# The router fed with turned sums ahead of the layer norm, the norm folded into its weights and logits

## The chip, the cores and the metric

The kernel runs on one core of a Trainium2 chip. The metric is device time in microseconds (us) of one execution. TensorE (PE in the profile, PEld for its weight loads), VectorE (DVE), ScalarE (ACT), GpSimd (POOL) and SyncE (SP) work from queues of their own and wait for one another on semaphores.

## What is computed

A decoder of four layers on 256 tokens of width 1024, all in float32. Each layer is a token mixer (gated DeltaNet, differential attention, gMLP, and gated DeltaNet again), a residual and layer norm, and then a mixture of 16 experts of which each token takes two. The router's weights are the same in all layers.

```python
h = layer_norm(DN_ALPHA * h + y, ln_mix_g[i], ln_mix_b[i])   # after the mixer
# grouped_moe, on t = h
scores = sigmoid(t @ w_router)                  # 16 experts
sel = scores + router_bias
best = argmax(sum of the two best sel in each group of 4)
top_idx = two best experts of group best; top_w = their scores, made to sum to 1
out = sum over the two experts of top_w * ((silu(t @ w1) * (t @ w3)) @ w2)
h = layer_norm(DN_ALPHA * h + out, ln_ffn_g[i], ln_ffn_b[i])
```

## The kernel before

The 256 tokens are two token tiles (`tt` = 0 and 1) of 128 partitions, `H` [128, 2, 1024]. The 1024 features are eight chunks (`k`) of 128. `HT` holds the activations turned, features on the partitions. Each engine's program is written out by hand in its order; there is no scheduler. PSUM has eight banks; the function `plan` gives each use of a bank a turn (`turns.take`), `fill` waits until the bank is free, `done` marks it filled, `emptied` frees it, and `wait_data` and `wait_copy` wait for either. Weights come through six ring slots and four more pieces of memory, loaded by SyncE as soon as a slot is free. One piece is part of `work` and is loaded after the last block of the mixer's output projection, one is half in `HT` and is loaded when the router's products (`rtq`) are done.

The end of a mixer is `heads_out` (`gmlp` for the third layer). TensorE makes four blocks of 128x512, called `y`: for each token tile two halves `nh`. In gMLP the order is the half outside and the token tile inside. VectorE's `add_mixed` adds each block to `H` and takes statistics; after the second of a token tile it aggregates them, ScalarE takes the square root (`ln_rstd`), VectorE refines the inverse (`root`), and `normalise` writes (H - mean) / deviation to `XH` in two halves.

Then, in the kernel before, `ht_chunks` turns `XH` on TensorE, and ScalarE and VectorE bring the eight chunks to `HT` with the norm's weight and shift as factor and addend for each partition. The router's eight products `rtq` put four chunks each beside one another in the columns of the array; ScalarE copies them to `logitT`, TensorE adds the four groups and turns them back (`fold`, bank `rt`), ScalarE takes Exp. VectorE's `route` then makes the decision of some 20 small operations, up to the mask of the two experts (`mask_ready`) and the gates. TensorE counts ranks from the mask, VectorE's `rank` and `experts` make selection matrices, and TensorE gathers the tokens of the first pair of experts out of `XH` (L2128) and begins their products (L2141).

In the DeltaNet layers the mixer starts with 24 convolution tiles (`conv`, six weight units `u` of four tiles `c`), each eight products L1788 on TensorE, then ScalarE and VectorE; after tile 7 come the products for the rates and after tile 11 their fold; VectorE works on the rates in `rates` after tile 13.

## Time and profile before

| | |
|---|---|
| median of 3 runs | 1846.61 us (1845.67 to 1847.07) |
| span of the profiled execution, first to last instruction | 1837.5 us |
| own time of the profiled execution | not listed |
| TensorE products busy | 1689.5 us, 92% of the span |
| VectorE busy | 659.4 us, 36% |
| ScalarE busy | 455.8 us, 25% |
| GpSimd busy | 164.8 us, 9% |
| mean granted clock of TensorE | 0.970 |
| bytes moved | 521.87 MB, mean 284 GB/s |

TensorE has most of the time, so what matters is the stretches in which it is not at full work, and what ends them. A record of one product in float32 is half an instruction: each instruction is two records (transposes are one).

### The profile page before, as it was taken

How to read it: one execution, taken by the hardware profiler on the slowest of the kernel's cores; microseconds unless marked ns; L12 is line 12 of the kernel's file. 1: busy time of each engine (PE TensorE's matmuls, PEld its weight loads, DVE VectorE, ACT ScalarE, POOL GpSimd, SP SyncE). 2: the span in 40 equal slices, each digit the busy share in tenths (PEclk: the TensorE clock that was granted, in tenths of full speed). 3: DMA queues.
4: the chain of work that ended last, by engine and by line, in shares of the span. 5: the costliest groups of instructions: out<-in, count | busy, mean ns of one | idle time of the engine just before them, and what ended most of it. 6: DMA issues, size and time to landing. Idle time of an engine off the chain costs nothing.

```text
span 1837.5 us, 24352 instructions
## 1 busy us (share of the span) xinstructions
PE 1689.5 (92%) x9130; PEld 873.0 (48%) x9130; DVE 659.4 (36%) x1397; ACT 455.8 (25%) x900; POOL 164.8 (9%) x129
## 2 busy tenths in 40 slices
PE   8998989998898779889999997899989998799996
PEld 7867643332584443333344544333348767433322
DVE  3443553221305562322222216322244445552223
ACT  1674312111204122111211101211123935111111
POOL 1013120000300100000030010000030131100000
PEclk9998989999999889999999998999999999999999
DMA  9631159999963379679983627899994420599996
GB/s 333 241 121 48 70 227 418 421 422 422 390 235 138 114 304 421 247 322 423 408 293 137 251 92 306 341 421 423 422 392 152 180 93 29 224 370 422 421 422 247
DMA packets 107163, 521.87 MB, mean 284 GB/s; under 512 B 10819, under 2 KB 19060, under 8 KB 65788
## 3 DMA queue, kind: packets, MB, share of 16 engines
q1 hardware_dynamic: 93680, 497.05, 67.5%
q10 hardware_dynamic: 11020, 14.07, 2.3%
q0 software_dynamic: 2304, 8.39, 1.2%
q8 instruction: 130, 2.13, 0.5%
q14 instruction: 29, 0.24, 0.0%
HBM read 510.03 MB, written 9.45 MB: 283 GB/s over the span
## 4 chain that ended last, share of the span: by engine, by line
PE 77%; DMA 9%; DVE 7%; ACT 3%; issue 2%; SPq 2%; DVEq 0%; ACTq 0%
PE bank L2141 19%; PE bank L1788 12%; PE bank L1796 11%; DMA ring<-in_e_w 9%; PE bank L2185 7%; PE bank L2218 5%; PE bank L1821 5%; PE bank L2101 3%; PE bank L1906 2%; SPq L552 2%; PE bank L2128 1%; DVE work L1631 1%; PE bank L2149 1%; PE bank L2229 1%; PE bank L2157 1%
## 5 line engine op out<-in xcount | busy, mean ns | idle before, releaser
L2141 PE MATMUL bank<-ring,work 128*64 128x512 f32 x1152 | 257.3, 594 | 11.9 <-DMA ring<-in_e_w 9.2
L1631 DVE TENSOR_TENSOR work<-bank,work 64x512 f32<-64x512 f32 x64 | 68.0, 1063 | 510.1 <-ACT work L1039 509.9
L1788 PE MATMUL bank<-HT,ring 128*128 128x256 f32 x1024 | 229.7, 384 | 0.0
L2185 PE MATMUL bank<-ring,work 128*64 128x512 f32 x896 | 207.3, 598 | 15.4 <-DMA ring<-in_e_w 7.7
L1788 PEld LDWEIGHTS bank<-HT,ring 128*128 128x128 f32 x1024 | 197.0, 193 | 36.6 <-issue 10.4
L1796 PE MATMUL bank<-ring,HT 128*128 128x512 f32 x448 | 196.4, 597 | 0.0
L2141 PEld LDWEIGHTS bank<-ring,work 128*64 128x64 f32 x1152 | 82.0, 137 | 170.3 <-issue 152.9
L1039 ACT ACTIVATE work<-bank 64x512 f32<-64x512 f32 x64 | 37.7, 589 | 426.2 <-PE bank L2141 426.2
L1796 PEld LDWEIGHTS bank<-ring,HT 128*128 128x128 f32 x448 | 84.7, 192 | 101.8 <-issue 101.8
L2218 PE MATMUL bank<-work 128*128 128x512 f32 x256 | 119.7, 611 | 5.2 <-DVE H L1654 5.2
L2185 PEld LDWEIGHTS bank<-ring,work 128*64 128x64 f32 x896 | 60.2, 136 | 127.0 <-issue 108.1
L2141 PE MATMUL bank<-work 128*64 128x512 f32 x384 | 115.8, 595 | 0.0
L647 POOL TENSOR_SCALAR gB<-gB 128x1024 f32<-128x1024 f32 x7 | 20.4, 2915 | 1027.6 <-DMA bB<-in_ln_ffn_b 708.0
L1262 DVE SCALAR_TENSOR_TENSOR work<-bank,convcols,work 128x255 f32<-128x255 f32 x144 | 69.2, 481 | 102.3 <-ACT work L840 98.8
L1065 ACT ACTIVATE work<-bank 64x512 f32<-64x512 f32 x128 | 75.7, 592 | 112.4 <-PE bank L2185 111.6
L2141 PE MATMUL bank<-early_slot,work 128*64 128x512 f32 x384 | 86.8, 594 | 0.3 <-DMA early_slot<-in_e_w 0.3
L1821 PE MATMUL bank<-ring,work 128*128 128x512 f32 x192 | 84.3, 597 | 0.0
L2218 PEld LDWEIGHTS bank<-work 128*128 128x128 f32 x256 | 46.9, 192 | 76.6 <-issue 69.4
L1582 DVE TENSOR_TENSOR H<-bank,H 128x512 f32<-128x512 f32 x112 | 70.1, 684 | 6.2 <-PE bank L2218 5.2
L1032 ACT ACTIVATE work<-bank 128x256 f32<-128x256 f32 x64 | 24.6, 384 | 179.2 <-PE bank L2149 179.1
L2141 PEld LDWEIGHTS bank<-work 128*64 128x64 f32 x384 | 34.8, 137 | 67.1 <-issue 66.3
L2141 PE MATMUL bank<-HT,work 128*64 128x512 f32 x128 | 57.5, 592 | 0.0
(321 smaller groups left out, 1786.7 us busy)
## 6 DMA issues: line engine op xcount, KB each, us to landing
ring<-in_e_w SPq DMA_DIRECT2D x144, 1024.0 KB, 16.2
ring<-in_e_w SPq DMA_DIRECT2D x56, 2048.0 KB, 18.0
early_slot<-in_e_w SPq DMA_DIRECT2D x48, 1024.0 KB, 15.5
work<-in_e_w SPq DMA_DIRECT2D x48, 1024.0 KB, 15.4
ring<-in_a_w_in SPq DMA_DIRECT2D x15, 2048.0 KB, 19.6
HT<-in_e_w SPq DMA_DIRECT2D x16, 1024.0 KB, 18.1
work<-in_e_w SPq DMA_DIRECT2D x8, 2048.0 KB, 13.7
ring<-in_c_w_in SPq DMA_DIRECT2D x8, 2048.0 KB, 25.3
```

The costliest lines, as they stand in the source:

```text
L1039: a(sil[j][CAP:, :], bank[b][0:CAP, :], ACT.Silu).then_inc(silu_h, 1)
L1065: ins = a(y_[CAP * j:CAP * (j + 1), nh * 512:(nh + 1) * 512], bank[b][nh * CAP:(nh + 1) * CAP, :], ACT.Copy)
L1262: ins = v.scalar_tensor_tensor(dst[:, back:SEQ], ps[:, 0:SEQ - back], convcols[:, j, col:col + 1], dst[:, back:SEQ], ALU.mult, ALU.add)
L1582: v.tensor_tensor(part(b), bank[b][:, :], part(b), ALU.add).then_inc(drained[b], 1)
L1631: v.tensor_tensor(by_m(h_[j]), bank[b][CAP:, :], sil[j][CAP:, :], ALU.mult).then_inc(drained[b], 1)
L1788: ins = mm(dst[:, 0:SEQ], wt[:, k, n * P:(n + 1) * P], HT[:, k, :], start=k == 0, stop=k == KC - 1)
L1796: ins = mm(dst[:, :], HT[:, k, tt * P:(tt + 1) * P], wt[:, k, :], start=k == 0, stop=k == KC - 1)
L1821: ins = mm(ps[:, :], turned(h, tt), wts[nh][:, h, :], start=h == 0, stop=h == HEADS - 1)
L2101: ins = mm(pss[tt][:, :], uT[:, k, tt * P:(tt + 1) * P], wts[k // 8][:, k % 8, :], start=k == 0, stop=k == 15)
L2141: ins = mm(bank[b][lo:lo + CAP, :], x[:, k, :], wt[k], start=k == 0, stop=k == KC - 1, skip_group_check=True)
L2185: ins = mm(bank[b][nh * CAP:(nh + 1) * CAP, :], h[:, m, :], w2[m][:, nh * 512:(nh + 1) * 512], start=m == 0, stop=m == 3, skip_group_check ...
L2218: mm(bank[b][:, :], selgT[:, tt * P:(tt + 1) * P], y_[:, nh * 512:(nh + 1) * 512], start=tt not in onto_h, stop=True, skip_group_check=tt ...
```

## The change

The router no longer reads the turned normalised rows but the turned sums H (residual plus mixer, ahead of the norm). With weight g, shift b, mean m and inverse deviation r, the logits are r * (H @ (g w)) - r * m * sum(g w) + sum(b w). The mean over features of H is itself linear, so the weights w' = g w - sum(g w) / 1024 take weight and mean, and the logits are r * (H @ w') + sum(b w).

- `route_weights` (VectorE): two products of the router's weights with the columns of g and b (`mixcols`). `route_sums` (TensorE): sums over the 128 partitions with a matrix of ones. `centre_weights` (VectorE): sums over the chunks and subtracts. In DeltaNet these stand after tile 13, after unit 3 and after tile 17; in attention after the six `flip` copies and ahead of the first logits; in gMLP ahead of the statistics, after the first unit and after the first two statistics.
- `turn_sums`: eight transposes of a token tile of H. Those of tile 0 stand between the last two blocks of the output projection (in gMLP four products into the last block), those of tile 1 between the router's products of tile 0 and of tile 1. The turned sums leave PSUM by plain copies of 128x512: three on ScalarE (`sums_turned`, ahead of the second square root), the last on VectorE.
- The router's products are 16 of 128 columns, eight for each token tile, in place of eight of 256. VectorE copies them to `logitT`, multiplies the folded logits by r and adds the shift; ScalarE takes Exp.
- `normalise` of token tile 1 is split: the first half ahead of the decision, the second behind the gates. GpSimd and TensorE's gather wait for it. `ht_chunks` for the odd phases is gone, with its eight copies and sixteen transposes.
- At the start eight more transposes of [8, 128] for `mixcols`; the router's weights are loaded in the other order of rows.

```diff
-        for k in range(KC):
-            turns.take(k, "ht", 2 * i + 1, k)
+        for tt in range(TT):
+            for g in range(2):
+                turns.take(2 * tt + g, "zt", i, tt, g)
         if with_moe:
-            turns.take(2, "rtq", i)
-            turns.take(0, "rt", i)
+            turns.take(4, "rtq", i)
+            turns.take(5, "rt", i)
...
+        w_route, w_raw = wr[:, :, 0:E], wr[:, :, E:]
+        mixcols = sb("mixcols", [P, KC, 2 * DEPTH])
+        wsum = sb("wsum", [P, 2, E])
...
+        w_shift = spread[:, :, :].rearrange("p a b -> p (a b)").rearrange("p (k e) -> p k e", k=KC)
...
-            small.append((wr[:, :, 0:E], w["w_router"].rearrange("(p k) n -> p k n", p=P)))
+            small.append((w_raw, w["w_router"].rearrange("(k p) n -> p k n", p=P)))
...
+            def sums_turned(i, tt, g):
+
+                emptied(a(HT[:, 4 * g:4 * g + 4, tt * P:(tt + 1) * P], wide(wait_data(act, "zt", i, tt, g)[:, :]), ACT.Copy), "zt", i, tt, g)
+
+            def ln_rstd(parts=1, turned=None):
 
                 nonlocal rsq
                 ahead(ACT.Sqrt)
                 for n in range(parts):
+                    if n and turned is not None:
+                        for tt, g in ((0, 0), (0, 1), (1, 0)):
+                            sums_turned(turned, tt, g)
...
-                emptied(a(logitT, wait_data(act, "rtq", i)[:, 0:SEQ], ACT.Copy), "rtq", i)
-                emptied(a(rt[:, 0, :], wait_data(act, "rt", i)[:, 0:TT * E], ACT.Exp, scale=-1.0), "rt", i)
+                wait_copy(act, "rt", i)
+                a(rt[:, 0, :], rt[:, 0, :], ACT.Exp, scale=-1.0).then_inc(logit_exp, 1)
...
-                ln_rstd(TT)
-                if 2 * i + 1 != last_phase:
-                    ht_chunks(2 * i + 1)
+                ln_rstd(TT, i)
...
                         if nh:
                             aggregate((tt,), 2)
+                            if tt:
+                                emptied(v.tensor_copy(HT[:, 4:8, P:], wide(wait_data(dve, "zt", i, 1, 1)[:, :])), "zt", i, 1, 1)
                             root((tt,))
-                            normalise(2 * i + 1, tt)
+                            if tt == 0:
+                                normalise(2 * i + 1, 0)
...
+            def route_weights(i):
+
+                dve.wait_ge(params_in, N_PARAMS)
+                v.tensor_tensor(w_route, w_raw, mixcols[:, :, i].unsqueeze(2).to_broadcast([P, KC, E]), ALU.mult).then_inc(w_scaled, 1)
+                v.tensor_tensor(w_shift, w_raw, mixcols[:, :, DEPTH + i].unsqueeze(2).to_broadcast([P, KC, E]), ALU.mult).then_inc(w_scaled, 1)
+
+            def centre_weights(i):
+
+                ps = wait_data(dve, "wsum", i)
+                emptied(v.tensor_reduce(wsum[:, :, :], ps[:, 0:SEQ].rearrange("p (s k e) -> p s e k", s=2, k=KC), AX, ALU.add), "wsum", i)
+                wait_copy(dve, "wsum", i)
+                v.scalar_tensor_tensor(w_route, wsum[:, 0, :].unsqueeze(1).to_broadcast([P, KC, E]), -1.0 / D, w_route, ALU.mult, ALU.add).then_inc(w_centred, 1)
...
                     if c == 13:
                         rates()
+                        route_weights(i)
+                    if c == 17:
+                        centre_weights(i)
...
+                emptied(v.tensor_copy(logitT, wait_data(dve, "rtq", i)[:, 0:SEQ]), "rtq", i)
+                ps = wait_data(dve, "rt", i)
+                for tt in range(TT):
+                    es = slice(tt * E, (tt + 1) * E)
+                    ins = v.scalar_tensor_tensor(rt[:, 0, es], ps[:, es], rs[:, 3, tt:tt + 1], wsum[:, 1, :], ALU.mult, ALU.add)
+                    if tt == 0:
+                        own.then(ins)
+                emptied(ins, "rt", i)
                 wait_copy(dve, "rt", i)
+                own.wait()
+                normalise(2 * i + 1, 1, (0,))
                 R = [rt[:, n, :] for n in range(8)]
                 V3 = lambda n: rt[:, n, :].rearrange("p (t e) -> p t e", t=TT)
+                dve.wait_ge(logit_exp, i + 1)
...
                 own.link(v.tensor_tensor(gates, V3(5), rs[:, 2, :].unsqueeze(2).to_broadcast([P, TT, E]), ALU.mult))
+                normalise(2 * i + 1, 1, (1,))
...
-                if 2 * i + 1 != last_phase:
-                    ht_chunks(2 * i + 1)
...
+            def turn_sums(i, tt):
+
+                for g in range(2):
+                    ps = fill("zt", i, tt, g)
+                    wait_copy(pe, "y", i, tt, g)
+                    for k in range(4 * g, 4 * g + 4):
+                        ins = tr(ps[:, (k % 4) * P:(k % 4 + 1) * P], H[:, tt, k * P:(k + 1) * P], ident)
+                    done(ins, "zt", i, tt, g)
+
+            def route_sums(i):
+
+                pe.wait_ge(w_scaled, 2 * i + 2)
+                ps = fill("wsum", i)
+                mm(ps[:, 0:P], ones[:, :], w_route, start=True, stop=True)
+                done(mm(ps[:, P:SEQ], ones[:, :], w_shift, start=True, stop=True), "wsum", i)
...
+                            if (tt, nh, h) == (1, 1, 0):
+                                turn_sums(i, 0)
...
+                    if u == 3:
+                        route_sums(i)
...
+                route_sums(i)
...
+                    if u == 4:
+                        route_sums(i)
...
+                            if (tt, nh, k) == (1, 1, 4):
+                                turn_sums(i, 0)
...
-                for k in range(KC):
-                    wait_copy(pe, "ht", 2 * i + 1, k)
-                    q = slice(2 * E * (k % 4), 2 * E * (k % 4 + 1))
-                    ins = mm(ps[q, 0:SEQ], wr[:, k, :], HT[:, k, :], start=k < 4, stop=k >= 4, skip_group_check=True)
+                pe.wait_ge(w_centred, i + 1)
+                for tt in range(TT):
+                    if tt:
+                        turn_sums(i, 1)
+                    for k in range(KC):
+                        if k % 4 == 0:
+                            wait_copy(pe, "zt", i, tt, k // 4)
+                        q = slice(2 * E * (k % 4), 2 * E * (k % 4 + 1))
+                        ts = slice(tt * P, (tt + 1) * P)
+                        ins = mm(ps[q, ts], wr[:, k, :], HT[:, k, ts], start=k < 4, stop=k >= 4, skip_group_check=True)
...
+                tr(ps[:, 8 * k:8 * k + 8], mixrows[:, k * P:(k + 1) * P], ident[0:2 * DEPTH, 0:2 * DEPTH])
```

TensorE at the end of layer 0's mixer; L1821 is the output projection, L1805 and L1779 are transposes, L2109 the router's products, L2114 the fold, L2120 the first ranks. Before:

```order
L1821 MATMUL bank<-ring,work 128x512 x12
L1805 MATMUL bank<-consts_sb,work 128x128 x8
L1821 MATMUL bank<-ring,work 128x512 x20
L1779 MATMUL bank<-consts_sb,work 128x128 x16
L2109 MATMUL bank<-HT,wr 32x256 x8
L2114 MATMUL bank<-consts_sb,work 128x16 x2
L2120 MATMUL bank<-work,consts_sb 128x32
```

And now, with L1886 for the projection, L1868 and L1836 for transposes, L2187 for the router's products:

```order
L1886 MATMUL bank<-ring,work 128x512 x12
L1868 MATMUL bank<-consts_sb,work 128x128 x8
L1886 MATMUL bank<-ring,work 128x512 x12
L1836 MATMUL bank<-consts_sb,H 128x128 x8
L1886 MATMUL bank<-ring,work 128x512 x8
L2187 MATMUL bank<-HT,wr 32x128 x8
L1836 MATMUL bank<-consts_sb,H 128x128 x8
L2187 MATMUL bank<-HT,wr 32x128 x8
```

Eight transposes moved in ahead of the last block of the projection, and the other eight stand between the two halves of the router's products.

VectorE from the last statistics of layer 0's mixer to the start of the decision (L1463 before). Before, with L1139 to L1143 the inverse root, L1159 the normalisation and L1116 the copies to HT:

```order
L1129 BN_AGGR mv<-stats 128x2
L1139 RECIPROCAL rs<-rs 128x1
L1141 SCALAR_TENSOR_TENSOR rs<-mv,rs 128x1
L1142 SCALAR_TENSOR_TENSOR rs<-rs 128x1
L1143 SCALAR_TENSOR_TENSOR rs<-rs 128x1
L1159 TENSOR_SCALAR work<-H,mv,rs 128x512 x2
L1116 TENSOR_SCALAR HT<-bank,lncols 128x256 x4
L1463 TENSOR_SCALAR work<-work 128x32
```

And now, where L1232 is the copy of turned sums, L1500 that of the router's products, L1504 scales the logits and L1514 begins the decision:

```order
L1145 BN_AGGR mv<-stats 128x2
L1232 COPY HT<-bank 128x4x128
L1155 RECIPROCAL rs<-rs 128x1
L1157 SCALAR_TENSOR_TENSOR rs<-mv,rs 128x1
L1158 SCALAR_TENSOR_TENSOR rs<-rs 128x1
L1159 SCALAR_TENSOR_TENSOR rs<-rs 128x1
L1500 COPY work<-bank 128x256
L1504 SCALAR_TENSOR_TENSOR work<-bank,rs,wsum 128x16 x2
L1175 TENSOR_SCALAR work<-H,mv,rs 128x512
L1514 TENSOR_SCALAR work<-work 128x32
```

One copy stands ahead of the inverse root, and the four copies with weight and shift are replaced by one of the products; one half of the normalisation has moved from here to behind the decision.

TensorE in the convolution phase of layer 0, around tile 15; L1851 are the tiles' products. Now:

```order
L1905 MATMUL bank<-consts_sb,work 128x16 x2
L1851 MATMUL bank<-HT,ring 128x256 x32
L1843 MATMUL bank<-wr,ones 128x128
L1844 MATMUL bank<-spread,ones 128x128
L1851 MATMUL bank<-HT,ring 128x256 x8
```

The two rows with ones are new; they stand between the tiles 15 and 16 and wait for VectorE's two products, which in VectorE's row stand behind the rates (L1254 before, L1286 now):

```order
L1285 TENSOR_SCALAR abr<-abr 128x16
L1286 TENSOR_TENSOR abr<-abr,gsc 128x16
L1240 TENSOR_TENSOR wr<-wr,mixcols 128x8x16
L1241 TENSOR_TENSOR spread<-wr,mixcols 128x128
L1294 SCALAR_TENSOR_TENSOR work<-bank,convcols,work 128x255
```

The rows of wr and spread are new there, and the convolution's operations of tile 14 follow behind them.

## Rows read from the trace of the kernel before

**Rows 1.** Chain that ended last, around layer 0: start, us, what

```profile
224.69 17.18 PE bank L1821 x40
257.80 6.20 PE bank L2128 x32
```

**Rows 2.** Waits, whole run: us in total, times, longest us

```profile
PE bank L2120 <- DVE work L1486: 16.8, 4, 4.2
```

**Rows 3.** Timeline, layer 0, after the last product: start, us, instruction, [idle before]

```profile
241.89 0.69 DVE L1208 TENSOR_TENSOR H<-bank,H 128x512 f32<-128x512 f32 x1 [5.45 <-PE bank L1821]
243.92 0.16 DVE L1139 RECIPROCAL rs<-rs 128x1 f32<-128x1 f32 x1 [0.36 <-ACT rs L795]
244.70 1.40 DVE L1159 TENSOR_SCALAR work<-H,mv,rs 128x512 f32<-128x512 f32 x2
247.22 1.94 PE L2109 MATMUL bank<-HT,wr 128*32 128x256 f32 x16
247.81 1.28 ACT L783 ACT_TABLE_LOAD   x1
249.34 0.38 ACT L1021 ACTIVATE work<-bank 128x256 f32<-128x256 f32 x1
249.87 0.59 PE L2114 MATMUL bank<-consts_sb,work 128*128 128x16 f32 x4 [0.71 <-ACT work L1021]
250.72 0.18 DVE L1463 TENSOR_SCALAR work<-work 128x32 f32<-128x32 f32 x1 [2.77 <-ACT work L1022]
```

**Rows 4.** Timeline, layer 0, routing decision on VectorE

```profile
251.55 0.29 DVE L1473 TENSOR_TENSOR work<-work 128x128 f32<-128x128 f32 x1
254.32 0.19 DVE L1486 SCALAR_TENSOR_TENSOR work<-work 128x32 f32<-128x32 f32 x1
255.19 0.19 DVE L1491 TENSOR_TENSOR placed<-work,rs 128x32 f32<-128x32 f32 x1
256.56 0.19 DVE L1497 TENSOR_TENSOR placed<-bank,work 128x32 f32<-128x32 f32 x1 [1.17 <-PE bank L2122]
```

**Rows 5.** Timeline, layer 0, TensorE, transposes inside the output projection

```profile
217.64 6.17 PE L1821 MATMUL bank<-ring,work 128*128 128x512 f32 x14
223.65 1.04 PE L1805 MATMUL bank<-consts_sb,work 128*128 128x128 f32 x8
224.52 1.02 PE L1821 MATMUL bank<-ring,work 128*128 128x512 f32 x2
```

**Rows 6.** Timelines of TensorE, layer 0, rates and 128-column products

```profile
42.60 0.56 PEld L1831 LDWEIGHTS bank<-HT,wab 128*16 128x16 f32 x16 [0.65 <-issue]
...
113.57 1.95 PE L1873 MATMUL bank<-consts_sb,abr 128*128 128x128 f32 x16
```

**Rows 7.** Single source lines: ns min/median/max, first and last start

```profile
L1238 DVE COPY work<-bank x6: 690/692/692, 211.5 to 1568.6; 128x512 f32<-128x512 f32 x6
...
L1113 DVE COPY HT<-bank x8: 412/415/425, 7.0 to 9.3; 128x256 f32<-128x256 f32 x8
...
L1159 DVE TENSOR_SCALAR work<-H,mv,rs x16: 739/745/1327, 231.1 to 1589.3; 128x512 f32<-128x512 f32 x16
```

**Rows 8.** Timelines, layer 0, convolution tiles 12 to 16, last rate instruction

```profile
57.87 17.51 PE L1788 MATMUL bank<-HT,ring 128*128 128x256 f32 x80
...
71.97 0.17 DVE L1254 TENSOR_TENSOR abr<-abr,gsc 128x16 f32<-128x16 f32 x1
```

**Rows 9.** Timeline, layer 1, TensorE's first attention logits

```profile
552.23 0.50 PE L2026 MATMUL bank<-work 64*128 64x128 f32 x4 [0.67 <-ACT work L959]
```

**Rows 10.** Windows: us, busy by engine (instructions), PEclk, DMA share, GB/s

```profile
11.00:17.00 6.00, 6.00 (x16) 4.81 (x16) 0.76 (x5) 0.00 (x0) 3.08 (x2) 1.00 1.28 245
17.00:23.00 6.00, 6.00 (x30) 5.28 (x29) 1.60 (x4) 3.49 (x4) 0.00 (x0) 1.00 1.08 359
...
257.00:258.00 1.00, 0.20 (x1) 0.20 (x2) 1.00 (x7) 0.00 (x0) 0.00 (x0) 0.50 0.05 16
262.00:263.00 1.00, 1.00 (x8) 1.00 (x7) 0.97 (x2) 0.00 (x0) 0.69 (x2) 0.61 1.00 401
```

More of the change, by code:

```diff
@@ L114, in plan @@
             turns.take(1, "ab", i)
+            turns.take(1, "wsum", i)
             for u in range(6):
@@ L158, in plan @@
                 unit(win[:, u * 512:(u + 1) * 512].rearrange("(k p) n -> p k n", p=P), ("v", i, TT - 1, nh))
+            turns.take(6, "wsum", i)
             for g in range(2):
@@ L174, in plan @@
             win, wout = w["c_w_in"][j], w["c_w_out"][j]
+            turns.take(0, "wsum", i)
             for u in (4, 5, 6, 7, 0, 1, 2, 3):
@@ L442, in trunk @@
         mask_ready = sem("mask_ready")
+        w_scaled = sem("w_scaled")
+        w_centred = sem("w_centred")
+        logit_exp = sem("logit_exp")
         sel_ready = sem("sel_ready")
@@ L1147, in rstd, with normalise @@
                 root((0, 1))
-            def normalise(phase, tt):
-                for kh in range(2):
+            def normalise(phase, tt, halves=(0, 1)):
+                for kh in halves:
                     dst = src = H[:, tt, kh * 512:(kh + 1) * 512]
@@ L1431, in gmlp @@
             def gmlp(i, j):
+                route_weights(i)
                 for b in range(4):
@@ L1435, in gmlp @@
                         block_stats(v_, tt, b)
+                    if b == 0:
+                        centre_weights(i)
                 dve.wait_ge(cpar_in, 48)
@@ L1770, in ht_chunks @@
                     return
-                src = XH if phase % 2 else H
                 pss = [fill("ht", phase, k) for k in range(KC)]
                 for tt in range(TT):
-                    if phase == 0:
-                        pe.wait_ge(x_ready[tt], 16)
+                    pe.wait_ge(x_ready[tt], 16)
                     for k in range(KC):
-                        if phase and k % 4 == 0:
-                            pe.wait_ge(xhat_ready, 6 * (phase // 2) + 2 * tt + k // 4 + 1)
-                        ins = tr(pss[k][:, tt * P:(tt + 1) * P], src[:, tt, k * P:(k + 1) * P], ident)
+                        ins = tr(pss[k][:, tt * P:(tt + 1) * P], H[:, tt, k * P:(k + 1) * P], ident)
                         if tt == TT - 1:
                             done(ins, "ht", phase, k)
+            def turn_sums(i, tt):
[10 more added lines that the diff above has]
+                done(mm(ps[:, P:SEQ], ones[:, :], w_shift, start=True, stop=True), "wsum", i)
             def rows(dst, wt, n, phase=None):
@@ L2191, in experts @@
                 ready = (E // 2 + 1) * i
+                pe.wait_ge(xhat_ready, 6 * i + 4)
                 pe.wait_ge(sel_ready, ready + 1)
```

12 lines of the change are left out of this document (6 added, 6 removed).

## The prediction

> **What bounds the kernel now.** I read the chain that ended last first, because TensorE is busy for 92% of the span and only that chain says which gaps count. Around layer 0 it runs through the output projection until 224.69 + 17.18 = 241.87 us and picks up on TensorE again at 257.80 us, with the gather of the experts' inputs [rows 1]. Between them lie 15.93 us in which TensorE only does small pieces, and the layers 1 to 3 have the same stretch. The list of waits says the same: the longest wait of TensorE by line is the one for the routing decision, 4.2 us in each of the four layers [rows 2]. So the change is read in this stretch, which I call the bridge, and then in whatever it adds to TensorE outside it.
>
> The timeline of the bridge in layer 0 [rows 3, 4]: VectorE adds the last block to H at 241.89, statistics and the inverse root end when the normalisation of the second token tile starts at 244.70 (two halves, 1.40 us), then transposes, evacuation with the norm's weight and shift, and the router's products from 247.22 for 1.94 us. ScalarE loads the table for Exp only then (247.81, 1.28 us), copies the logits at 249.34, TensorE folds them at 249.87, and the decision begins at 250.72. From the last product to that is 250.72 - 241.87 = 8.85 us. The decision ends with the mask at 254.51 and the gates at 255.38; the ranks are read at 256.56.
>
> **What else could set the end.** The weights of the experts stream for most of a layer, but in the microsecond from 257 the DMA share is 0.05 [rows 10]: all free slots are full, and the stream waits for TensorE to start. An earlier start of the experts therefore frees slots earlier, and I take the whole layer to move with it.
>
> **The new bridge, step by step.** Time runs from the end of the last product of the output projection, call it T.
> - TensorE first does the router's products of tile 0 (8 of 32x128). Four of them lie in the four column groups of the array and run together: 8 products of the rates, of the same build, take 0.56 us of weight loads [rows 6]. The old ones took 1.94 us, but those waited for their chunks one by one [rows 3]. I take 0.65, with 1.6 as upper bound.
> - Then 8 transposes of tile 1, 1.04 us [rows 5]: T + 1.70. Its second four need the add, which ends near T + 0.7 and hides behind the products.
> - VectorE, done with the statistics by then, copies four blocks of 128x512 out of PSUM, 0.69 us [rows 7]: T + 2.44 with a hand-over of 0.05.
> - The inverse root is 244.70 - 243.92 = 0.78 us [rows 3]: T + 3.25. The products of tile 1 (another 0.3 to 0.8 us) hide behind it.
> - The copy of the summed products, 128x256, 0.42 us [rows 7]: T + 3.70.
> - Hand-over to TensorE 249.87 - 249.72 = 0.15, fold 0.59 [rows 3]: T + 4.44.
> - Two operations that put deviation and shift on the logits, at the 0.19 of a 128x32 one [rows 4], with gaps 0.44: T + 4.88.
> - Half of the normalisation of tile 1 stands ahead of the decision, 0.75 us [rows 7]; Exp on ScalarE runs beside it. The decision starts at T + 5.65.
>
> The other half of the normalisation stands behind the gates. They end at 255.38, VectorE waits until 256.56 anyway in layer 0 [rows 4], so 0.75 us fit; cost nothing, and at most 0.4 where that gap is shorter. Exp needs its table by T + 4.9. The load can start when the second root on ScalarE is done, about T + 2.3, and takes 1.28 us by the row [rows 3], so it is ready at T + 3.6 and hidden. The Trainium skill, "ScalarE: Activation LUTs", section "What ACT_TABLE_LOAD costs", adds a drain of about 1.38 us to such a switch. By its price the table is ready near T + 5.0, Exp ends near T + 5.2, which still lies under the half normalisation; the sum is the same by both.
>
> What is moved into the output projection: the 8 transposes of tile 0 now stand between its last two blocks. The same is to be seen before, where 8 transposes stand between products: the last product starts at 223.22, the next at 224.52 instead of at 223.65 [rows 5], so 0.87 us. Then the bridge up to the decision is 0.87 + 5.65 = 6.52 instead of 8.85 us: **2.33 us less**. Nothing behind the decision changes its length. Four layers: **-9.3 us**.
>
> **What is added outside the bridge.** Each layer scales the router's weights on VectorE (two 128x128 operations), sums them over the features on TensorE (two products of 128x128) and centres them on VectorE (two operations).
> - TensorE's two products: 16 records of that kind take 1.95 us [rows 6], these are 4, 0.47 us. In the layers 0, 2 and 3 TensorE is without a gap at that place, so they are paid: 1.4 us. In layer 1 they stand ahead of the logits, where TensorE idles 0.67 us for ScalarE [rows 9]: 0.1 us.
> - In the layers 0 and 3 they also wait. They stand after convolution tile 15, which by [rows 8] (five tiles in 17.51 us) ends at 57.87 + 4 x 3.46 = 71.7 us. VectorE scales the weights only behind the rates, whose last instruction ends at 72.14 [rows 8]; two operations of 0.29 [rows 4] make it 72.7. TensorE stands still for **1.0 us**, and everything behind it in its queue moves by as much: 2.0 us for both layers. Bounds: 0 if VectorE were early, 1.5.
> - Two centring operations on VectorE fall into its waits there; nothing.
> - At the start 8 more small transposes stand ahead of the first convolution. TensorE does 16 records in the six microseconds from 11 us and 30 in the next six [rows 10]: it is held up by the first weights, which arrive under a full DMA, by about 3 us. One microsecond more ahead of that is covered; if not, it costs 1.0.
> - SyncE's queue: the load into the last slot waits for the last product (0.87 later), that into HT for the router's products (now about T + 3.1, some 3 us earlier). Both are done before the stream pauses at 257.
>
> Sum: -9.3 + 1.4 + 0.1 + 2.0 = **-5.8 us**. The profiled execution has a span of 1837.5 us, and its own time is not given; the median of the timed runs is 1846.6, 9.1 us more, which I leave as it is. 1846.6 - 5.8 = **1840.8 us**.
>
> **The rivals.**
> - *A, as above*: 1840.8, chance 0.60. Its own range, from the bounds (products of the router 0.65 to 1.6, stall 0 to 1.5, start 0 to 1): 1838 to 1844.
> - *B, more than that.* If the stall of 1.0 us does not come, and TensorE, now without long pauses in the first half of the bridge, does the gather faster. At half clock from 257.80 until within the microsecond from 262 (mean 0.61) [rows 1, 10], the gather takes 6.20 us; two more microseconds at full clock are worth 1 us. That in four layers and 2.0 us of stalls: 1834.8. Chance 0.12. Against it: the pause for the decision becomes longer, not shorter.
> - *C, the small pieces on TensorE don't overlap.* The products of tile 0 cost 1.6 us and delay the transposes behind them, those of tile 1 end after the inverse root by 0.3, and the start costs 1.0: 4 x 1.25 + 1.0 = 6 back, 1846.6, no change. Chance 0.15, with what lies between it and A.
> - *D, slower: the clock.* TensorE ran at 0.50 in the microsecond from 257 and returned to full clock within the one from 262, 4 to 5 us after the gather began [rows 10]. TensorE now rests from about T + 4.4 until the mask at T + 9.4, 5.0 us instead of 4.2 [rows 2]. If that makes the clock return later, into the first expert's products, each microsecond later costs 0.5. Three microseconds later in each layer, 6 us in all, take the gain away; five make it 1851. Chance 0.05. The rows speak against it: already after 4.2 us the whole gather starts at half clock, and it can't start lower. The Trainium skill, "TensorE: Matmul & The Clock Gate", section "What's actually happening", has only these two levels, and sustained activity bringing the upper one back. By that rule the return depends on the gather's own activity, which is the same as before, so it gives A; a chance shift of the return can move single layers by half a microsecond either way.
> - *E, hidden by the weights.* If the DMA stream sets the end of the layers 0, 2 and 3 from a start that doesn't move, their 7.0 us are lost while the additions in front stay: +1.2, 1847.8, no change. Chance 0.08. Against it stands the pause of the DMA at 257 [rows 10].
>
> **How the numbers follow.** 0.2% of 1846.6 is 3.7 us, about what a measurement of this kernel can tell from no change. Faster is below 1842.9: B and nine tenths of A, less a little for D's neighbours, 0.66. Slower is above 1850.3: D, 0.05. The rest, 0.29, is no change. The range for 8 in 10 leaves out D, half of E and the low end of B: 1836.5 to 1847.
>
> **What the changed profile would show.** The bridge of layer 0 from last product to gather 15.93 - 2.33 - 0.87 = 12.7 us, with the decision starting 5.65 us after the last product; the new transposes 0.87 us between the last two blocks; an idle time of TensorE of about 1 us ahead of the weight sums in the layers 0 and 3, named as waiting for VectorE; 0.47 us for the sums; DMA still pausing ahead of the experts; TensorE's wait for the mask near 5 us. The forecast is wrong if the router's products of tile 0 take over 1.2 us, if the DMA no longer pauses, or if the gather is longer than 7 us.

## The result, and the profile after

The changed kernel took 1833.16 us (median of 4 runs, 1826.68 to 1836.82), the kernel before 1846.73 (4 runs, 1845.67 to 1847.07): ratio 0.9929, 95% interval 0.9907 to 0.9951. That is faster, as forecast, but 7.6 us below the predicted 1840.8 and under the range, which began at 1836.5. Three of the four runs of before are those of the table ahead of the prediction, and all four lie high and close together: over 59 later runs beside the experiments the same kernel lay between 1837.7 and 1849.5, median 1842.5, and 7 of the 59 reached 1845.67. Why this set lies high isn't shown. Where the text below says "the time of before", it is the one of the same set of runs, about 1842.5.

The page of the changed kernel, which answers to the table of before:

```profile
span 1824.8 us, 24555 instructions
PE 1685.4 (92%) x9218; PEld 869.8 (48%) x9218; DVE 663.2 (36%) x1414; ACT 453.4 (25%) x892; POOL 163.8 (9%) x128
```

This execution took 1826.68 us, so 1.9 us lie around its span. The chain that ended last, around layer 0, which answers to [rows 1] (start, us, what):

```profile
218.77 10.30 PE bank L1886 x24
255.19 13.91 PE bank L2219 x64
```

The bridge of layer 0, from the end of TensorE's last product at 236.82 to the gather at 248.78; it answers to [rows 3, 4]. L1886 are the projection's products, L2187 the router's, L1836 transposes, L2192 the fold:

```profile
234.94 1.88 PE L1886 MATMUL bank<-ring,work 128*128 128x512 f32 x4
236.75 0.65 PE L2187 MATMUL bank<-HT,wr 128*32 128x128 f32 x16
237.32 1.09 PE L1836 MATMUL bank<-consts_sb,H 128*128 128x128 f32 x8
238.45 0.69 DVE L1232 COPY HT<-bank 128x512 f32<-128x512 f32 x1
238.55 0.29 ACT L813 ACTIVATE rs<-mv,epsc 128x1 f32<-128x1 f32 x1
238.66 0.96 PE L2187 MATMUL bank<-HT,wr 128*32 128x128 f32 x16 [0.25 <-ACT HT L800]
238.86 1.28 ACT L794 ACT_TABLE_LOAD   x1
239.06 0.15 DVE L1155 RECIPROCAL rs<-rs 128x1 f32<-128x1 f32 x1
239.63 0.16 DVE L1159 SCALAR_TENSOR_TENSOR rs<-rs 128x1 f32<-128x1 f32 x1
239.83 0.42 DVE L1500 COPY work<-bank 128x256 f32<-128x256 f32 x1
240.40 0.59 PE L2192 MATMUL bank<-consts_sb,work 128*128 128x16 f32 x4 [0.78 <-DVE work L1500]
241.03 0.38 DVE L1504 SCALAR_TENSOR_TENSOR work<-bank,rs,wsum 128x16 f32<-128x16 f32 x2 [0.77 <-PE bank L2192]
241.44 0.74 DVE L1175 TENSOR_SCALAR work<-H,mv,rs 128x512 f32<-128x512 f32 x1
242.10 0.18 DVE L1514 TENSOR_SCALAR work<-work 128x32 f32<-128x32 f32 x1
245.69 0.19 DVE L1537 SCALAR_TENSOR_TENSOR work<-work 128x32 f32<-128x32 f32 x1
246.03 0.61 PE L2198 MATMUL bank<-work,consts_sb 128*128 128x32 f32 x2 [5.04 <-DVE work L1537]
246.79 0.76 DVE L1175 TENSOR_SCALAR work<-H,mv,rs 128x512 f32<-128x512 f32 x1
248.78 6.41 PE L2206 MATMUL bank<-work 128*128 128x128 f32 x32 [1.32 <-issue]
```

The reader is to see three things. The products of tile 0 take 0.65 us as sixteen records; the decision starts at 242.10, 5.28 us after the last product, where 8.85 us passed before; and some VectorE operations begin up to 0.08 us before the record of the one ahead has ended (238.45 + 0.69 = 239.14, next start 239.06; 241.44 + 0.74 = 242.18, next start 242.10). In all the bridge takes 248.78 - 236.82 = 11.96 us; in the four layers 11.96, 11.96, 11.96 and 11.97, where before they were 15.94, 15.59, 15.72 and 15.58 (62.83 in all, now 47.85).

TensorE's waits, whole run (us in total, times, longest), which answer to [rows 2]:

```profile
PE bank L2198 <- DVE work L1537: 20.1, 4, 5.0
PE bank L1843 <- DVE spread L1241: 1.3, 2, 0.7
PE bank L2219 <- issue: 1.6, 1, 1.6
```

The wait for the mask is 5.0 us as forecast. The second line is the new stall, at the weight sums in the layers 0 and 3. The third is a pause that the forecast doesn't have, in the first experts of layer 2; it is taken up below. At the weight sums of layer 0, TensorE:

```profile
71.45 0.49 PE L1843 MATMUL bank<-wr,ones 128*128 128x128 f32 x2 [0.67 <-DVE spread L1241]
71.78 0.39 PE L1844 MATMUL bank<-spread,ones 128*128 128x128 f32 x2
72.00 1.25 PE L1851 MATMUL bank<-HT,ring 128*128 128x256 f32 x5
```

From the start of tile 12 to that of tile 16 it takes 15.28 us, before 13.90: 1.38 us more, stall and sums together (forecast 1.47), in layer 0 and in layer 3 alike.

Windows of the changed kernel, in layer 0 as in [rows 10] and then ahead of the gather of layer 2 (PEclk, DMA share and GB/s are the last three columns):

```profile
11.00:17.00 6.00, 6.00 (x22) 4.92 (x21) 0.89 (x6) 0.00 (x0) 3.13 (x2) 0.72 1.28 245
251.00:252.00 1.00, 1.00 (x7) 1.00 (x6) 0.00 (x0) 0.45 (x1) 0.51 (x1) 0.50 0.06 25
1104.00:1108.00 4.00, 1.43 (x6) 1.35 (x6) 3.62 (x19) 0.00 (x0) 0.00 (x0) 0.50 1.01 422
```

In layer 0 the weights' stream still pauses during the gather (0.06), and the first convolution starts at 11.20 us, before at 11.15. In layer 2 the stream doesn't pause ahead of the gather (1.01), and it didn't before either (1.02 from 1118 to 1122 us); [rows 10] had read layer 0 only.

The third wait above, TensorE in layer 2, the second expert of the first pair:

```profile
1121.83 7.09 PE L2219 MATMUL bank<-ring,work 128*64 128x512 f32 x32 [1.56 <-issue]
```

The traces of e1, e3, e11, e7 and e9, which are described below, have it with 1.5 to 1.7 us at the same products, e6 with 0.8 us after its longer bridge, e10 and the kernel before not at all. So in this layer the earlier start isn't passed on in full. The profile names no releaser. In the trace a conditional branch of TensorE stands ahead of these products (L2368); it lasts 5.8 us here and 0.3 us in layer 2 of before. It lasts 0.3 us in e10 too, where the DMA share is as high, so a full stream alone doesn't explain it; what holds the branch isn't shown.

### The profile page after: what moved, and what is told of

It is laid out like the page before. It is cut to its first block, busy times and chain, and to the rows that moved or that the text cites. A ratio compares the mean times of both kernels' runs of the same rounds, so it can differ in the third digit from the quotient of the medians.

```text
span 1824.8 us, 24555 instructions
## 1 busy us (share of the span) xinstructions
PE 1685.4 (92%) x9218; PEld 869.8 (48%) x9218; DVE 663.2 (36%) x1414; ACT 453.4 (25%) x892; POOL 163.8 (9%) x128
## 4 chain that ended last, share of the span: by engine, by line
PE 76%; DMA 9%; DVE 8%; issue 2%; ACT 2%; SPq 2%; DVEq 0%; ACTq 0%; POOL 0%
PE bank L2219 20%; PE bank L1851 12%; PE bank L1859 11%; DMA ring<-in_e_w 9%; PE bank L2263 7%; PE bank L1886 5%; PE bank L2297 4%; PE bank L2173 3%; PE bank L1973 2%; SPq L563 2%; PE bank L2206 1%; DVE work L1683 1%; PE bank L2227 1%; PE bank L2308 1%; PE bank L2235 1%
## 5 line engine op out<-in xcount | busy, mean ns | idle before, releaser
L2219 PE MATMUL bank<-ring,work 128*64 128x512 f32 x1152 | 257.3, 595 | 13.6 <-DMA ring<-in_e_w 9.4
L1851 PE MATMUL bank<-HT,ring 128*128 128x256 f32 x1024 | 229.6, 383 | 0.0
L1851 PEld LDWEIGHTS bank<-HT,ring 128*128 128x128 f32 x1024 | 196.4, 193 | 36.4 <-issue 10.4
L2297 PE MATMUL bank<-work 128*128 128x512 f32 x256 | 118.0, 604 | 5.2 <-DVE H L1706 5.2
L1886 PE MATMUL bank<-ring,work 128*128 128x512 f32 x192 | 84.7, 597 | 0.0
L2297 PEld LDWEIGHTS bank<-work 128*128 128x128 f32 x256 | 46.3, 189 | 75.8 <-issue 68.6
## 6 DMA issues: line engine op xcount, KB each, us to landing
work<-in_e_w SPq DMA_DIRECT2D x8, 2048.0 KB, 13.6
```

The costliest lines, as they stand in the source:

```text
L1851: ins = mm(dst[:, 0:SEQ], wt[:, k, n * P:(n + 1) * P], HT[:, k, :], start=k == 0, stop=k == KC - 1)
L1886: ins = mm(ps[:, :], turned(h, tt), wts[nh][:, h, :], start=h == 0, stop=h == HEADS - 1)
L2219: ins = mm(bank[b][lo:lo + CAP, :], x[:, k, :], wt[k], start=k == 0, stop=k == KC - 1, skip_group_check=True)
L2297: mm(bank[b][:, :], selgT[:, tt * P:(tt + 1) * P], y_[:, nh * 512:(nh + 1) * 512], start=tt not in onto_h, stop=True, skip_group_check=tt ...
```

## The experiments

Ratios are to the kernel before on the same chip, with 95% intervals. The mean granted clock is that over the runs, not only the profiled one. e1 to e4 ran on one chip, e5 to e8 on a second, e9 to e11 on a third, so across these groups the ratios compare better than the medians.

| run | median us | ratio | clock | bridges, us |
|---|---|---|---|---|
| before (59 runs) | 1842.5 | 1 | 0.967 | 62.8 |
| e8 before again | 1843.8 | 1.0003 (0.9990 to 1.0016) | 0.966 | 62.9 |
| e1 change again | 1831.9 | 0.9935 (0.9919 to 0.9951) | 0.970 | 47.9 |
| e2 preparation alone | 1843.6 | 1.0005 (0.9993 to 1.0017) | 0.969 | 62.3 |
| e4 start transposes alone | 1843.3 | 1.0005 (0.9991 to 1.0019) | 0.966 | 63.1 |
| e5 twelve of them | 1844.4 | 1.0008 (0.9994 to 1.0023) | 0.967 | 63.0 |
| e6 whole norm first | 1835.3 | 0.9955 (0.9938 to 0.9972) | 0.968 | 50.7 |
| e3 sums one unit later | 1829.9 | 0.9920 (0.9900 to 0.9939) | 0.971 | 47.9 |
| e11 the same again | 1830.6 | 0.9937 (0.9923 to 0.9951) | 0.970 | 47.9 |
| e7 transposes behind | 1832.3 | 0.9946 (0.9929 to 0.9963) | 0.969 | 48.4 |
| e9 e3 and e7 together | 1831.7 | 0.9939 (0.9926 to 0.9952) | 0.969 | 48.5 |
| e10 prepared once (part of the computation left out) | 1821.9 | 0.9887 (0.9873 to 0.9901) | 0.971 | 47.9 |

**The change again, e1.** No edit.

> The changed kernel once more, for a second profile and more times. Its four runs so far spread from 1826.7 to 1836.8 us where the kernel before spreads over 1.4 us. Theory P (placement and clock): the kernel before pays about 6 us in the DeltaNet inverse of layer 0, where TensorE waits 2.3 us for its own instructions at 152 us and the clock then falls to half; the changed kernel, whose profiled run had no such wait, avoids it in some executions or in all. P expects a bridge of 11.97 us in all four layers again (that is fixed), and the spread to come from the granted clock in the inverses of layers 0 and 3 (140 to 210 us and 1490 to 1545 us). Rival R (bridge alone): the profiled run was lucky elsewhere, and the gain that stays is the bridge's, 4 x 2.9 = 11.5 us less 2 to 3.5 us for the additions, 8 to 9.5 us, 1837 to 1839 us.

Measured 1831.90 against 1842.31 of before, 10.4 us less by the medians; the ratio gives 12.0 us and its interval 9.0 to 14.9 us. The four bridges are 11.97, 11.96, 11.97 and 11.97 us: the bridge is a fixed gain, and what varies is elsewhere.

**The preparation alone, e2.** The kernel before with the scaled, summed and centred router weights, which it doesn't use, and with the start transposes:

```diff
+                    if u == 3:
+                        route_sums(i)
...
+                        route_weights(i)
+                    if c == 17:
+                        centre_weights(i)
```

> The kernel before with the weight preparation alone (scaling, sums, centring, the extra transposes at the start), the bridge untouched; the prepared weights are not used. Forecast's terms: two stalls of 0.7 us (as measured after), sums of 0.4 us in three layers, so +2.6 us, 1849.3 us. Theory P expects this kernel to lose the 2.3 us wait for instructions at 152 us, because the added instructions shift all that follow, and to run about 6 us faster there, so about 1843 us, 3 to 4 us below the kernel before. Rival R expects +2 to +3.5 us.

The time rose by 0.9 us by the ratio and 1.3 us by the medians (-1.3 to +3.1 us). The gaps in its trace are those of the changed kernel, 3.2 us in all, just above the interval. So the preparation as a whole costs something between nothing and these 3 us, not more; what takes back part of the gaps isn't shown.

**Later sums, e3 and e11.**

```diff
-                    if u == 3:
+                    if u == 4:
                         route_sums(i)
...
-                    if c == 17:
+                    if c == 21:
                         centre_weights(i)
```

> The changed kernel with the weight sums one unit (four convolution tiles) later in the DeltaNet layers, and the centring four tiles later. By the stall measured, 0.67 us in each of the layers 0 and 3, this gains 1.3 us if time in front of the inverse passes through; if the inverse's clock depends on when it begins, the sum can differ by several us either way, and the profile shows it between 140 and 210 us.

> The changed kernel with the weight sums one unit later, the same as before under this name, beside the other two on one chip. By the steps 1.3 us under the changed kernel (1830.6); the earlier run of it gave 1829.85. The bridges stay at 11.97 us, the idle time of TensorE ahead of the sums in the layers 0 and 3 is under 0.05 us.

The wait of L1843 for VectorE is gone in both. TensorE in layer 0 of e11:

```profile
88.21 1.02 PE L1919 MATMUL bank<-work,ones 128*128 128x512 f32 x2
89.07 0.38 PE L1843 MATMUL bank<-wr,ones 128*128 128x128 f32 x2
89.29 0.39 PE L1844 MATMUL bank<-spread,ones 128*128 128x128 f32 x2
```

The sums follow on the product ahead of them with no idle time in brackets. From the start of tile 12 to that of tile 20 it takes 31.59 us, against 32.53 in the changed kernel and 31.14 before, in both DeltaNet layers. So the sums by themselves cost 0.45 us and the stall 0.94 us, more than the 0.67 us in brackets, and the later place gains 1.9 us in the trace where 1.3 were expected. The times are 2.0 and 1.3 us below e1, but the ratio of e11 (0.9937) isn't below that of e1 (0.9935), and the intervals overlap: the gain is shown in the trace, and by the times only suggested.

**The start transposes, e4 and e5.** Eight, and then twelve, small transposes at the start of the kernel before, without anything else of the change:

```diff
+                tr(ps[:, 8 * k:8 * k + 8], mixrows[:, k * P:(k + 1) * P], ident[0:2 * DEPTH, 0:2 * DEPTH])
```

> The kernel before with nothing but the eight extra small transposes at the start, whose time is covered by the wait for the first weights (the convolution started 0.05 us later after the change). Sixteen more instructions stand ahead of everything on TensorE. Theory P: the wait for instructions at 152 us (2.3 us) moves to another place or vanishes, and with it up to 6 us: 1840 to 1847 us, the profile showing where. Rival R: no change, 1846.6 within 0.7 us, the wait at the same place.

> The kernel before with twelve small transposes at the start instead of eight (four are done twice), so that as many products stand ahead of the inverse of layer 0 as in the kernel with the weight preparation alone. In the kernel before TensorE's wait for its own instructions came after 134 records of L1906, with eight transposes more after 126. Theory P: the place in the program decides; here it stands after 122 records or, as in the preparation alone, is gone, and if it is gone the end of layer 0's mixer comes some 5 us earlier (236 to 237 us instead of 241.8). Rival T (time): the wait comes from weights and instructions sharing the DMA at that time, 2 us earlier than in the kernel with the preparation; it stays, after record 122, and nothing is gained.

These were made because the inverse of layer 0 (L1906, 640 records of tiny products) had a pause in the first trace that was absent in the changed kernel. TensorE in before, in e8 and in e4:

```profile
154.25 1.65 PE L1906 MATMUL bank<-HT 64*64 64x64 f32 x25 [2.29 <-issue]
```

```profile
151.65 1.02 PE L1906 MATMUL bank<-HT 64*64 64x64 f32 x26 [1.54 <-issue]
```

```profile
154.05 0.27 PE L1906 MATMUL bank<-HT,work 64*64 64x64 f32 x2 [2.65 <-issue]
```

In before and e8 it stands after 134 records of L1906, in e4, with eight transposes more ahead, after 126. With twelve (e5) there is none, and still the time of e5 isn't below that of before (1.0008, 0.9994 to 1.0023). So the pause depends on the place in the program, and its absence is worth 1.1 us at most by this interval: it isn't what made the changed kernel better than forecast. That theory falls. The eight transposes of e4 cost nothing that its times can show (-1.7 to +3.5 us).

**Before again, e8.** No edit.

> The kernel before again, for a second profile. Its runs of the first call lie between 1837.7 and 1849.5 us. Theory P: the wait for instructions at 152 us is at the same record (after 134) again, the four bridges are 15.6 to 16.1 us again, and what differs between executions is the granted clock in the small products of the mixers and in the tails of the experts.

Its layer 0 up to the end of the mixer took 234.18 us and that of the first profile 241.86, the same program. The window from 144 to 176 us, in before and in e8, shows the greater part of it:

```profile
144.00:176.00 32.00, 26.58 (x439) 23.50 (x439) 10.51 (x26) 9.80 (x25) 11.20 (x16) 0.79 0.18 68
```

```profile
144.00:176.00 32.00, 27.09 (x542) 24.72 (x544) 14.60 (x32) 13.31 (x35) 11.09 (x15) 0.95 0.18 69
```

In the same 32 us TensorE did 439 records at a mean granted clock of 0.79, or 542 at 0.95. The whole inverse took 48.8 us in before and 44.6 in e8, 4.2 of the 7.7 us; the rest lies ahead of it and behind it. A single pair of profiles can't be subtracted in such a stretch; the bridges can, because they repeat.

**The whole norm ahead of the decision, e6.**

```diff
-                normalise(2 * i + 1, 1, (0,))
+                normalise(2 * i + 1, 1)
...
-                normalise(2 * i + 1, 1, (1,))
```

> The changed kernel with both halves of token tile 1's normalisation ahead of the decision. If VectorE's queue is what the bridge waits for, each bridge grows by the 0.66 to 0.75 us of one half, from 11.97 to 12.6 or 12.7 us, and the time by 2.6 to 3.0 us over the changed kernel. If the second half was not hidden where it stood, the bridge grows by less.

The bridges grew to 12.68, 12.68, 12.67 and 12.68 us, 0.71 each and 2.8 together; the time is 3.4 us above e1 by the medians, with overlapping intervals of the ratios, and 3.0 us above e7, which ran beside it. VectorE:

```profile
241.25 0.38 DVE L1504 SCALAR_TENSOR_TENSOR work<-bank,rs,wsum 128x16 f32<-128x16 f32 x2 [0.77 <-PE bank L2191]
241.66 1.39 DVE L1175 TENSOR_SCALAR work<-H,mv,rs 128x512 f32<-128x512 f32 x2
242.97 0.17 DVE L1514 TENSOR_SCALAR work<-work 128x32 f32<-128x32 f32 x1
```

The second half is paid in full ahead of the decision and hidden behind the gates. So VectorE's queue sets this part of the bridge.

**The first transposes behind the last product, e7 and e9.** Those of tile 0 no longer stand inside the projection; e9 has the later sums of e3 as well.

```diff
-                            if (tt, nh, h) == (1, 1, 0):
-                                turn_sums(i, 0)
...
+                turn_sums(i, 0)
+                turn_sums(i, 1)
                 for tt in range(TT):
-                    if tt:
-                        turn_sums(i, 1)
```

> The changed kernel with the transposes of tile 0 behind the last product, ahead of those of tile 1, and all router products behind both. The output projection loses its 0.87 us in each layer (3.5 us). The bridge grows, because three copies of ScalarE now stand one behind another ahead of the second root: by 0.4 to 0.9 us each (1.6 to 3.6 us). Sum 0 to 2 us faster than the changed kernel if the forecast's reading of the insertion (paid in full on TensorE) is right; slower by up to 1 us if the bridge grows by more.

> The changed kernel with both edits that the runs before suggest: the weight sums one unit later in the DeltaNet layers, and the eight transposes of token tile 0 behind the last product in place of ahead of it. By the sum of the steps read so far: the stall of 0.67 us goes in two layers (-1.3), the transposes' insertion of 0.88 us goes in four layers and the bridge gets 0.14 us longer (-2.9), so the bridge is 12.11 us and the time 4.2 us below the changed kernel, about 1827.7 on the base of 1831.9. Rival, that the transposes cost nothing where they stood, because the time that they take is idle time of the stream of weights given back later: 1830.5, as the one with later sums alone.

TensorE in layer 0 of e7:

```profile
234.48 1.45 PE L1884 MATMUL bank<-ring,work 128*128 128x512 f32 x3
235.77 1.91 PE L1836 MATMUL bank<-consts_sb,H 128*128 128x128 f32 x16
237.61 1.28 PE L2183 MATMUL bank<-HT,wr 128*32 128x128 f32 x32
```

Sixteen transposes and all the products end at 238.89, 3.0 us after the last product; VectorE needs the time anyway for the add, the statistics, the copy and the root. The bridges are 12.10 to 12.12 us, 0.14 longer, and the 0.88 us of the insertion are gone, a gain of 2.9 us on paper. Neither run has it: e7 is 0.4 us above e1, e9 1.2 and 1.9 above e11 and e3. Part of where it went is to be seen behind layer 1's bridge. From that gather to the last product of layer 2 it takes 452.6 us in both, against 449.5, 449.7, 449.6 and 449.6 in the changed kernel, e1, e3 and e11, although 0.88 us of transposes are out of this stretch. A difference of 3.5 us lies in sixteen records, the last products of an extra pass of the experts (gB) and the products behind it (L2297). TensorE in the changed kernel, in e7, and in e2, the kernel before with the preparation alone:

```profile
722.25 1.99 PE L2392 MATMUL bank<-gB,work 64*128 64x512 f32 x8 [0.70 <-ACT gB L1067]
726.82 3.70 PE L2297 MATMUL bank<-work 128*128 128x512 f32 x8 [2.59 <-DVE H L1706]
```

```profile
721.41 3.78 PE L2388 MATMUL bank<-gB,work 64*128 64x512 f32 x8 [0.70 <-ACT gB L1067]
727.78 5.40 PE L2293 MATMUL bank<-work 128*128 128x512 f32 x8 [2.59 <-DVE H L1706]
```

```profile
730.31 3.79 PE L2357 MATMUL bank<-gB,work 64*128 64x512 f32 x8 [0.70 <-ACT gB L1058]
736.68 5.40 PE L2262 MATMUL bank<-work 128*128 128x512 f32 x8 [2.59 <-DVE H L1685]
```

The same products cost 1.8 and 1.7 us more, in e9 (3.79 and 5.40 us) as in e7. The windows tell it as clock, in the changed kernel and then in e9:

```profile
718.00:722.00 4.00, 3.40 (x16) 0.59 (x16) 0.00 (x0) 0.50 (x2) 0.00 (x0) 0.57 1.02 426
722.00:726.00 4.00, 1.99 (x8) 0.69 (x8) 1.72 (x3) 0.19 (x1) 0.00 (x0) 1.00 0.59 248
```

```profile
720.00:724.00 4.00, 3.19 (x18) 0.78 (x20) 0.00 (x0) 0.65 (x2) 0.00 (x0) 0.61 1.02 424
724.00:728.00 4.00, 3.51 (x8) 0.91 (x8) 0.44 (x1) 0.00 (x0) 0.00 (x0) 0.54 0.73 303
```

After the sparse start of the pass the clock falls in both kernels; in the changed one it is back (1.00) when the eight products of L2392 begin, in e9 it is not (0.54). Whether this follows from the edit isn't shown. Both kernels with the edit have it and the changed kernel, e1, e3 and e11 don't; but e2 has the same two durations without the edit, and its stretch there is as long (452.3 us), and e5 and e6 have the second of them (5.40 us).

**Prepared once, e10.** The preparation runs in layer 0 only; the layers 1 to 3 route by the weights of layer 0, so part of the computation is changed.

```diff
             def route_weights(i):
+                if i:
+                    return
```

> The changed kernel, but the router's weights are scaled, summed and centred in layer 0 alone, and the layers 1 to 3 use those of layer 0; their own preparation is left out of the computation. If the preparation costs what its gaps on TensorE show (0.1 in layer 1, 0.43 in layer 2, 1.40 in layer 3), the time is 1.9 us below the changed kernel, about 1830.0. If, as its measured effect in the kernel before suggests (0.9 us for all four layers), it costs less than its gaps, the time falls by under 0.7 us, to about 1831.3. In both cases the bridges stay at 11.97 us each.

1821.92 us is 10 us below e1 and 8.6 below e11, which ran beside it, far from both expectations, but it can't be read as the price of the preparation. Other routing means other counts of tokens for each expert, and an expert with many tokens takes an extra pass. The second products of such passes, whole run, in the changed kernel and in e10:

```profile
L2255 PE MATMUL bank<-ring,work 128*32 128x512 f32 x48 | 7.2, 732 | 1.8 <-ACT work L1065 1.8
```

```profile
L2264 PE MATMUL bank<-ring,work 128*32 128x512 f32 x32 | 5.1, 770 | 1.2 <-ACT work L1068 1.2
```

Sixteen more read `work` in either kernel. At sixteen records a pass, e10 does three passes, the changed kernel four. The stretch from layer 2's gather to layer 3's last product fell to 458.05 us, from 466.8 to 471.1 in the changed kernel, e1, e3 and e11, while the two earlier stretches didn't move (388.4 and 449.3, against 385.9 to 389.0 and 449.5 to 449.7). So the experiment failed; at most it says that nothing large was hidden in the preparation of the layers 1 and 2.

## Why the prediction was right in its mechanism and wrong in its size

What held: TensorE's chain sets the end, and the bridge is shortened in all four layers; in layer 0 the DMA stream pauses as before; the insertion costs 0.88 us in each layer (in layer 0, 218.77 to 236.82 is 18.05, before 17.18); the sums and the stall cost 1.38 us for each DeltaNet layer, 0.45 and 0.94 (forecast 0.47 and 1.0); the start transposes cost nothing that e4 can show; the second half of the norm is hidden. Rival C is refuted by the 0.65 us of tile 0's products, D by gathers of 6.4, 5.5, 5.2 and 5.9 us (before 6.2, 5.9, 6.0, 5.2), B by the stall, which came, and by the first gather, which wasn't faster. The measured 1833.16 us lies near B's 1834.8, by luck, since neither of B's two causes happened. The drain of 1.38 us that was cited from the Trainium skill, "ScalarE: Activation LUTs", section "What ACT_TABLE_LOAD costs", does not show as a time of its own here: the load starts at 238.86, 0.02 us after the root's record, and the next ScalarE instruction at 240.16, 0.02 after the load's. Its price would have been hidden under VectorE's work anyhow.

Rival E, that the ends of the layers stay, is refuted in the main. From the gather of layer 0 to the last product of layer 1 it takes 385.9, 389.0, 387.8 and 387.7 us in the changed kernel, e1, e3 and e11, and 384.4, 388.4, 386.6 and 387.6 in before, e8, e4 and e5: 0.9 us more as a mean, which is about the insertion, and not the 3.7 us by which the bridge is shorter. What failed is the step "I take the whole layer to move with it" as it was made for all layers from a pause read in layer 0. In layer 2 the stream doesn't pause, and 1.6 us of the earlier start end in TensorE's new pause. It isn't a clear loss of the whole, because pauses without a releaser (over 0.1 us, outside the bridges) add up to 8.2, 6.4, 7.6 and 6.1 us in the traces of before, e8, e4 and e5, and to 6.8, 7.3, 7.1 and 7.0 in those of the changed kernel, e1, e3 and e11.

**First failed step: the base.** "The profiled execution has a span of 1837.5 us ... the median of the timed runs is 1846.6, 9.1 us more, which I leave as it is." Around the span lie 2.0 to 2.2 us in every kernel timed (means over their runs). The 9.1 us were 2 us of that, and 7 us between one run of the kernel and three others that lay in the upper part of its spread. On the median of 59 runs, 1842.5, the same sum of -5.8 gives 1836.7, so 4 of the 7.6 us are the base's. The forecast change itself was too small as well: -5.8 us, where -13.6 were measured beside the high base and -10.4 in e1.

**Second: the size of the bridge's term.** It said "Then the bridge up to the decision is 0.87 + 5.65 = 6.52 instead of 8.85 us: 2.33 us less. Nothing behind the decision changes its length." Measured: 5.28 + 0.88 = 6.16, so 2.69 us less up to the decision in layer 0 and 8.90 - 6.16 = 2.74 as a mean. The 0.37 us come in small steps, mostly because whole records were added end to start: VectorE's copy (one block of 128x512, not the four that the text of the prediction has beside the price of one) ends at T + 2.32 (forecast 2.44), the root at 2.97 (3.25), the copy of the products at 3.43 (3.70), the fold at 4.17 (4.44), the logits at 4.59 (4.88), and the half norm overlaps the decision's start by 0.08. The rows of before could have told it: two normalisations took 1.40 us [rows 3], one is 0.745 [rows 7]. And from the decision's start to the gather it was 7.07 us in layer 0 before and 6.71 in the others, and is 6.68 now. Over four layers the bridges and the insertion give 47.85 + 3.5 - 62.83 = -11.5 us in place of -9.3.

**The sum now.** -11.5 for the bridges with the insertion, +3.2 for the preparation (2 x 1.38, and 0.44 in layer 2; nothing in layer 1, where the first logits start 1.05 us after the start of the last product ahead of them in both kernels; forecast 3.5): -8.3 us. Measured were -10.4 by e1's medians and -12.0 by its ratio, 9.0 to 14.9 by its interval. Some 2 to 4 us are left.

The traces say where, but not why. The spans of the changed kernel and e1 are 12.5 us shorter as a mean than those of before, e8, e4 and e5, so 4.2 us are left in them, and nearly all of it lies in layer 0's mixer. Up to its last product it takes 236.8 us in both, where 2.3 us more than before were due; before it took 241.9, 234.2, 241.7 and 238.3. That is the stretch in which one program alone differs by 7.7 us, so this may be chance. The granted clock is another sign: its mean over the runs is 0.967 before and 0.970 after, and within the runs of one kernel a thousandth of clock goes with 0.8 us of time (153 runs, each against its own kernel's mean), 2.2 us for the difference. But part of it, some 0.6 of a thousandth, is the shorter bridge itself: its length times the missing share of the clock, over four layers, is 12.3 us in place of 13.8. In e2 the preparation measured less than its gaps. None of this is shown beyond its interval, and what makes up the rest stays open.

By the medians the best kernel is the changed one with its sums one unit later (e3, e11: 1829.9 and 1830.6), by 1 to 2 us, within the intervals.

## What to carry to other kernels

Where a small decision sits between two long streams of products, do ahead of it, among the products, what doesn't need the values that come last (here the norm's weight, mean and shift went into the router's weights), and then order the waiting engine's queue so that only what the decision needs stands ahead of it: the second half normalisation, put ahead of it, cost 0.71 us in each layer. Read in every layer, not only in the first, whether an earlier start is passed on. The idle time in brackets isn't the whole price of a stall: 0.67 us of it cost 0.94. Take the base of a forecast from the spread of many runs, and the span's surroundings from one run's own time. Before subtracting two profiles, look for stretches in which the same program differs, and compare the parts that repeat.

## What the runs showed that I had not expected

- The same program takes 234.2 or 241.9 us for its first mixer, with a granted clock of 0.95 or 0.79 in the first 30 us of the inverse, which are the greater part of the difference (e8, before).
- A pause of 1.5 to 2.7 us in TensorE's dense small products stands at a fixed place in the program and moves with the number of instructions ahead of it (134 records in two traces, 126 with eight more ahead, none with twelve more); the profile names no releaser.
- The same sixteen records of products at an extra pass cost 3.5 us more in some traces (e7, e9 and also e2), at a granted clock of 0.54 in place of 1.00 in the window of e9.
- An earlier start of the experts ends in a new pause of 1.6 us in layer 2, behind a branch that lasts 5.8 us in place of 0.3.
- Eight products of 32 columns in four column groups, with 128 tokens, take 0.65 us, against 1.04 us for eight 128x128 transposes.
